# Norm sums in the producing stage, conditioning slots between stages and a split output projection, in a two-layer mixer kernel on one core

**Trace summary.** The page is one execution under the profiler, slowest core; times in us unless marked ns, Lnnn a source line. Parts: engine busy times, 40 slices in busy tenths (PEclk is TensorE's granted clock), DMA queues, the critical chain, the costliest instruction groups (busy, mean ns, idle before and its releaser), DMA issues. The chain is left out here.

```text
span 2077.6 us, 34244 instructions
## 1 busy us (share of the span) xinstructions
PE 1755.0 (84%) x13776; PEld 1510.0 (73%) x13776; DVE 776.6 (37%) x1075; ACT 671.5 (32%) x985; POOL 116.8 (6%) x241
## 2 busy tenths in 40 slices
PE   4899997965547799999799995978997677879998
PEld 3899996953335599999699993965444334579998
DVE  0534345332224333433544342410007555154443
ACT  1333324343331233332433323440016433043322
POOL 0000000012310000000000000011210122000000
PEclk8899998986756999999799995986997878989999
DMA  9666542444920466666244343342425355234430
GB/s 402 257 269 269 207 162 88 157 150 172 346 75 24 166 280 243 257 249 264 88 156 163 138 156 119 126 182 86 139 79 207 101 172 179 76 118 163 150 134 26
DMA packets 70370, 352.88 MB, mean 170 GB/s; under 512 B 11455, under 2 KB 34767, under 8 KB 54256
## 3 DMA queue, kind: packets, MB, share of 16 engines
q1 hardware_dynamic: 58992, 317.51, 40.4%
q0 software_dynamic: 11264, 33.76, 5.1%
HBM read 341.46 MB, written 18.03 MB: 173 GB/s over the span
## 5 line engine op out<-in xcount | busy, mean ns | idle before, releaser
L419 DVE TENSOR_TENSOR sb_Wlow<-sb_ring,sb_Whigh 128x2048 fp32r<-128x2048 f32 x136 | 311.6, 2293 | 292.0 <-ACT sb_Whigh L416 292.0
L416 ACT ACTIVATE sb_Whigh<-sb_ring 128x2048 fp32r<-128x2048 f32 x136 | 259.7, 1911 | 195.6 <-PE PS L499 195.6
L499 PE MATMUL PS<-sb_Hhigh,sb_Whigh 128*128 128x320 f32 x1408 | 244.7, 317 | 24.2 <-DVE sb_Wlow L419 12.7
L499 PEld LDWEIGHTS PS<-sb_Hhigh,sb_Whigh 128*128 128x128 f32 x1408 | 218.3, 192 | 32.0 <-issue 17.2
L499 PE MATMUL PS<-sb_Hlow,sb_Whigh 128*128 128x320 f32 x1408 | 240.9, 314 | 0.0
L499 PE MATMUL PS<-sb_Hhigh,sb_Wlow 128*128 128x320 f32 x1408 | 237.7, 311 | 0.0
L499 PEld LDWEIGHTS PS<-sb_Hlow,sb_Whigh 128*128 128x128 f32 x1408 | 217.8, 190 | 1.5
L499 PEld LDWEIGHTS PS<-sb_Hhigh,sb_Wlow 128*128 128x128 f32 x1408 | 216.5, 190 | 0.0
L590 ACT ACTIVATE sb_S<-PS 128x320 f32<-128x320 f32 x88 | 38.6, 439 | 444.9 <-PE PS L499 444.9
L633 DVE TENSOR_TENSOR sb_S<-sb_S,PS 128x320 f32<-128x320 f32 x88 | 42.9, 488 | 281.6 <-ACT sb_S L590 281.6
L499 PE MATMUL PS<-sb_Ghigh,sb_Whigh 128*128 128x320 f32 x704 | 119.2, 310 | 0.0
(11 more groups left out here) (427 smaller groups left out, 1989.5 us busy)
## 6 DMA issues: line engine op xcount, KB each, us to landing
sb_ring<-w_slots SPq DMA_DIRECT2D x119, 2048.0 KB, 7.9
sb_s_K<-sb_kT SPq DMA_DIRECT2D x32, 256.0 KB, 6.2
sb_s_K<-sb_kT POOLq DMA_DIRECT2D x32, 256.0 KB, 5.7
sb_s_V<-sb_v SPq DMA_DIRECT2D x32, 256.0 KB
sb_s_V<-sb_v POOLq DMA_DIRECT2D x32, 256.0 KB, 5.3
sb_KS<-slc_kT SPq DMA_DIRECT2D x64, 128.0 KB, 2.1
sb_C<-cmp_k POOLq DMA_DIRECT2D x32, 128.0 KB, 2.7
sb_C<-cmp_k SPq DMA_DIRECT2D x32, 128.0 KB, 2.5
```

What stands on the lines that cost most here:

```text
L416: nc.scalar.activation(Ws[0][:, b], columns, ACT.Copy).then_inc(high_done.sem, 1)
L419: nc.vector.tensor_tensor(Ws[1][:, b], columns, Ws[0][:, b], ALU.subtract).then_inc(low_done.sem, 1)
L499: mm = nc.tensor.matmul(to, Ws[w][:, b, q % KT, i, :], ins[x][:, q, :], start=(first and a == 0 and q == tiles[0]), stop=(last and a == 2 ...
```

**Starting point.**

| What | Value |
|---|---|
| Profiled execution, its time | 2079.15 us |
| Profiled execution, its span | 2077.6 us |
| Mean granted TensorE clock | 0.89 of full |
| PE busy | 1755.0 us, 84% of the span |
| VectorE busy, ScalarE busy | 776.6 us, 671.5 us |
| HBM traffic over the span | 173 GB/s |
| Conditioning matmuls (L271), 36 slots | 79.3 us busy |
| First 64 us: DMA busy share, GB/s | 0.97, 406 |
| 820 to 900 us (second FFN): DMA busy share, GB/s | 0.65, 256 |
| 1250 to 1300 us: PE busy, granted clock | 29.11 us, 0.54 |
| Last output projection matmul (L678) starts at | 1816.1 us |
| Final store of 1.3 MB (L2678) issued at; span ends | 2071.41 us; 2077.6 us |

**Computes.**

```python
def rms(x, g):
    y = xf * lax.rsqrt(jnp.mean(xf * xf, axis=-1, keepdims=True) + EPS)
    return (y * g)
def modulate(x, g, shift, scale):
    return rms(x, g) * (1 + scale) + shift
def swiglu(h, w_in, w_out):                    # w_in 1024 x 5632, w_out 2816 x 1024
    a, b = jnp.split(h @ w_in, 2, axis=-1)
    return (jax.nn.silu(a) * b) @ w_out
def trunk(x, c, past, ...):
    for li in range(2):
        mod = (jax.nn.silu(c) @ ada_w[li] + ada_b[li]).reshape(B, 9, 1, 1024)
        h = modulate(x, norm_g[li, 0], mod[:, 0], mod[:, 1])
        x = x + 0.5 * mod[:, 2] * swiglu(h, ffn_w_in[li, 0], ffn_w_out[li, 0])
        h = modulate(x, norm_g[li, 1], mod[:, 3], mod[:, 4])
        if li % 2 == 0:
            out, st = even_mixer(h, ...)       # stick-breaking attention, gated linear attention, @ w_out
        else:
            out, st = odd_mixer(h, ...)        # compressed, selected and window attention, bias by distance, @ w_out
        x = x + mod[:, 5] * out
        h = modulate(x, norm_g[li, 2], mod[:, 6], mod[:, 7])
        x = x + 0.5 * mod[:, 8] * swiglu(h, ffn_w_in[li, 1], ffn_w_out[li, 1])
```

**Change tried.** It alters the borders between the stages, the order of the slots, and the output projections.

- The stage that produces the residual squares its tiles and adds the squares as each pair is gated; the last tile (tile 7) is left over, and the next stage gates and squares it. The next stage then has two matmuls for the sum.
- The producing stage also loads the table for logarithm and exponential and makes the high part of the next stage's first weights.
- The first stage takes four conditioning slots. Two stand at the head of each of five stages (both input projections and the last three FFNs), ten between the slots of the first FFN, twelve between those of the second. The host order of the slots is kept; a list maps the order of the ring to it.
- The first slot of a stage is multiplied pass by pass, so that products with high parts come before those that need low parts.
- The output projections split weights and inputs and multiply in three fp32r passes.
- The block that builds the bias tables goes: its row table is made in the first stage, the prompt's table (16 matmul groups, a store of it) is no longer made, and the prompt's bias is read from the row table by 32 transfers of 8 partitions in place of 2 of 128. The side loads of the mixers are issued within the projection.
- The result is stored pair by pair in the last FFN. Loads of the table for logarithm and exponential are also placed ahead in three places of the mixers.

```diff
+ADA_FIRST = 2 * D // 512
...
+ADA_PLAN = {(0, 0): ([], [(0, c) for c in (4, 5, 6, 7, 8, 9, 12, 13, 14, 15)]),
+            (0, 1): ([(0, 16), (0, 17)], [(1, c) for c in (0, 1, 2, 3, 6, 7, 8, 9, 12, 13, 14, 15)]),
+            (1, 0): ([(1, 4), (1, 5)], []),
+            (1, 1): ([(1, 16), (1, 17)], [])}
+PROJECT_FILL = [[(0, 10), (0, 11)], [(1, 10), (1, 11)]]
+
...
+                  for kind, k in ffn_slots(fill, inner)]
+    first = order.index(stages[0][2])
+    order[first - 1], order[first] = order[first], order[first - 1]
+    return order
+
+
...
-        def first_ada_stage(n0):
...
+        def first_ada_stage(after):
...
                     for a in range(ADA_FIRST):
-                        ada_products(pe, n0, 0, a, a)
+                        ada_products(pe, 0, 0, a if a < ADA_FIRST - 1 else ADA_FIRST, a)
+                        if a == 0:
+                            distances()
...
+                    act.dma_start(one_hot[:], io["one_hot"]).then_inc(table_in.sem, 16)
                     for a in range(ADA_FIRST):
                         ada_copy(act, a)
+                        if a == 0:
+                            act.wait_ge(summed.sem, summed.at(1))
+                            nc.scalar.activation(F[:], PS[:, 0:3, :].rearrange("p a n -> p (a n)")[:, 0:NDIST],
+                                                 ACT.Copy).then_inc(act_step.sem, 1)
+                            act.wait_ge(act_step.sem, act_step.at(1))
+                            act.dma_start(io["bias_rows"], F[:]).then_inc(loads.sem, 16)
+                            for pair in range(3):
+                                nc.scalar.activation(H[:, 2 * pair:2 * pair + 2, :], X[:, 2 * pair:2 * pair + 2, :],
+                                                     ACT.Square).then_inc(squared.sem, 1)
+                            nc.scalar.activation(H[:, TOP - 1, :], X[:, TOP - 1, :], ACT.Square).then_inc(squared.sem, 1)
+                            nc.scalar.activation(H[:, TOP, :], X[:, TOP, :], ACT.Square).then_inc(squared.sem, 2)
+                        if a == ADA_FIRST - 2:
+                            next_high(act, after, 0)
...
-        def squares(act):
-            for c in range(SQUARES):
-                nc.scalar.activation(H[:, 2 * c:2 * c + 2, :], X[:, 2 * c:2 * c + 2, :], ACT.Square)\
-                    .then_inc(squared.sem, 1)
-
-        def sum_squares(dve):
-
-            dve.wait_ge(squared.sem, squared.at(1))
-            for c in range(1, SQUARES):
-                dve.wait_ge(squared.sem, squared.at(c + 1))
-                nc.vector.tensor_tensor(H[:, 0:2, :], H[:, 0:2, :], H[:, 2 * c:2 * c + 2, :], ALU.add)\
-                    .then_inc(tiles_summed.sem, 1)
-                dve.wait_ge(tiles_summed.sem, tiles_summed.at(c))
-
-        def norm_pe(pe):
-            pe.wait_ge(tiles_summed.sem, tiles_summed.at(SQUARES - 1))
-            for k in range(2):
-                mm = nc.tensor.matmul(PS[:, NORM_BANK, 0:NT], ones[:], H[:, k, :], start=(k == 0), stop=(k == 1))
-            mm.then_inc(summed.sem, 1)
-
-        def norm_deviation(act):
+            act_step.close(1)
+            pool_step.close(1)
+            summed.close(1)
+            loads.close(16)
+            table_in.close(32)
+
+
+
...
+        def square_pair(act, pair, past, gate_at):
+
+            act.wait_ge(gate_ready.sem, gate_ready.at(gate_at + 3 * pair + 3))
+            nc.scalar.activation(H[:, 2 * pair:2 * pair + 2, :], X[:, 2 * pair:2 * pair + 2, :], ACT.Square)\
+                .then_inc(squared.sem, 1)
...
+        def add_squares(dve, n, past):
+
+            to, other, there = [(slice(0, 2), slice(2, 4), 2), (slice(0, 2), slice(4, 6), 3), (0, 1, 3), (0, 6, 4)][n]
+            dve.wait_ge(squared.sem, squared.at(past * SQUARES + there))
+            if n:
+                dve.wait_ge(tiles_summed.sem, tiles_summed.at(past * SUMS + n))
+            nc.vector.tensor_tensor(H[:, to, :], H[:, to, :], H[:, other, :], ALU.add).then_inc(tiles_summed.sem, 1)
+
...
+        def add_tile(dve, layer, i, k, bank, gate_at, read_at):
+
+            mod, m = mods[layer], k - 6
+            nc.vector.scalar_tensor_tensor(out=X[:, k, 0:NPR], in0=PS[:, bank, 0:NPR], scalar=mod[:, i, k, 0:1],
+                                           in1=X[:, k, 0:NPR], op0=ALU.mult, op1=ALU.add).then_inc(gate_ready.sem, 1)
...
+        def next_high(act, after, pieces):
+
+            n, columns = after
+            nc.scalar.preload_act_table_set("natural_log_exp_and_others")
+            act.wait_ge(landed[n % RING].sem, 16 * (n // RING + 1))
+            if pieces:
+                act.wait_ge(unit_done.sem, unit_done.at(pieces - 1))
+            piece_high(act, 0, columns(n, 0))
+
+
+
+        def head_pe(pe, n0, fill):
+            if fill:
+                ada_products(pe, n0, 0, 0, 0)
+            pe.wait_ge(tiles_summed.sem, tiles_summed.at(SUMS))
+            nc.tensor.matmul(PS[:, NORM_BANK, 0:NT], ones[:], H[:, 0, :], start=True, stop=False)
+            pe.wait_ge(squared.sem, squared.at(SQUARES))
+            nc.tensor.matmul(PS[:, NORM_BANK, 0:NT], ones[:], H[:, TOP, :], start=False, stop=True).then_inc(summed.sem, 1)
+            for a in range(1, len(fill)):
+                ada_products(pe, n0, 0, a, a)
+
+        def head_slot(pe, Hs, fill):
+
+            def part(m, w, x, first, last):
+                for k in range(KT):
+                    if m == w == x == 0:
+                        pe.wait_ge(h_ready.sem, h_ready.at(k + 1))
+                    if m == 0 and x == 1:
+                        pe.wait_ge(h_low.sem, h_low.at(k + 1))
+                    for i in range(2):
+                        mm = nc.tensor.matmul(PS[:, 2 * m + i, 0:NT], Ws[w][:, m, k, i, :], Hs[x][:, k, 0:NT],
+                                              start=(first and k == 0), stop=(last and k == KT - 1),
+                                              skip_group_check=True)
+                return mm
+            pe.wait_ge(high_done.sem, high_done.at(1))
+            part(0, 0, 0, True, False)
+            pe.wait_ge(low_done.sem, low_done.at(1))
+            part(0, 1, 0, False, False)
+            if fill:
+                ada_turn(pe, len(fill) - 1)
+            pe.wait_ge(high_done.sem, high_done.at(2))
+            part(1, 0, 0, True, False)
+            part(0, 0, 1, False, True).then_inc(unit_done.sem, 1)
+            part(1, 0, 1, False, False)
+            pe.wait_ge(low_done.sem, low_done.at(2))
+            part(1, 1, 0, False, True).then_inc(unit_done.sem, 1)
+
+        def head_act(act, layer, i, Hs, fill, finish):
+            if finish is not None:
+                act.wait_ge(gate_ready.sem, gate_ready.at(GATES - 1))
+                nc.scalar.activation(H[:, TOP, 0:NPR], X[:, TOP, 0:NPR], ACT.Square).then_inc(squared.sem, 1)
+                act.wait_ge(gate_ready.sem, gate_ready.at(GATES))
+                nc.scalar.activation(H[:, TOP, NPR:NT], X[:, TOP, NPR:NT], ACT.Square).then_inc(squared.sem, 1)
+            if fill:
+                ada_copy(act, 0)
             act.wait_ge(summed.sem, summed.at(1))
             nc.scalar.activation(rstd[:], PS[:, NORM_BANK, 0:NT], ACT.Ln, scale=1.0 / D, bias=eps[:, 0:1])\
                 .then_inc(variance.sem, 1)
             act.wait_ge(variance.sem, variance.at(1))
             nc.scalar.activation(rstd[:], rstd[:], ACT.Exp, scale=-0.5).then_inc(deviation.sem, 1)
...
+        def head_dve(dve, layer, i, Hs, fill, finish, pieces, step):
+
+            def low(m):
+                dve.wait_ge(high_done.sem, high_done.at(m + 1))
+                piece_low(dve, m, pieces[m])
+            if finish is not None:
+                add_tile(dve, finish[0], finish[1], TOP, finish[2], 0, 0)
+            low(0)
+            dve.wait_ge(summed.sem, summed.at(1))
+            part = H[:, :, NPR:NT].rearrange("p k (b l) -> p k b l", l=LS)
+            step(nc.vector.tensor_tensor(part, X[:, :, NPR:NT].rearrange("p k (b l) -> p k b l", l=LS),
+                                         per_seq(gains[layer], i), ALU.mult))
             dve.wait_ge(deviation.sem, deviation.at(1))
...
+                    if after is None:
+                        for pair in range(KT // 2):
+                            sp.wait_ge(gate_ready.sem, gate_ready.at(gate_at + 3 * pair + 3))
+                            store(sp, io["yT"][:, 2 * pair:2 * pair + 2, :], X[:, 2 * pair:2 * pair + 2, :])
+                        sp.wait_ge(stored.sem, stored.at(16 * (KT // 2)))
...
+                            elif after is not None:
+                                o = p - UNITS
+                                if o in (2 * OUT_GROUPS - 1, 2 * OUT_GROUPS):
+                                    square_pair(act, o - 2 * OUT_GROUPS + 1, past, gate_at)
+                                elif p == PIECES - 2:
+                                    next_high(act, after, PIECES)
+                                    square_pair(act, 2, past, gate_at)
```

(138 more changed lines are left out.)

651 lines of the change are left out of this document (337 added, 314 removed).

**Effect.** Faster: a run takes 7.3% less time than it did.

The changed kernel takes 1925.9 us (median of 4 runs, 1915.9 to 1933.72) against 2078.84 us before (2068.37 to 2079.63): ratio 0.9269, 95% interval 0.9224 to 0.9315, so 153 us less.

What follows compares the result with a forecast made beforehand. The prediction held that TensorE sets the pace inside an FFN and that most of what the change removes lies on the path that sets the end. Savings of 127 us less 12 gave 1963 us, range 1935 to 1998.

Steps and rivals of the forecast that it cites:

- the main mechanism: Whole kernel: the change acts where TensorE idles or does work that need not lie there, mostly on the end-setting path.
- the saving in the four other borders: Norm borders other than the odd projection's: 15 us read ahead of the last FFN, about 9 us expected each, 25 us saved.
- the even mixer, which it put at nothing: Even mixer: no term of the 127 us sum names this stage.
- Start, 20 us saved: Ahead of the first product: it begins near 44 us instead of 64.00 us, 20 us saved.
- Odd projection's border, 39 us saved: Last FFN product to first odd projection product: 48 us, 20.6 of them table matmuls, falls to about 9 us.
- the even projection's extra load block about 4 more: Border to the even projection: its extra load block gives about 4 us beyond the four borders' 25 us.
- Conditioning slots inside FFNs, 28 to 22, 16 us saved: Inside FFNs: conditioning slots fall from 28 to 22 at about 2.6 us each, 16 us saved.
- Output projections, 10 us saved: Output projections: 72.2 us becomes 58 us for 384 matmuls at 0.150 us, less some waiting for the split.
- final store, 3 us: End of the kernel: the final store overlaps, 3 us saved.
- Less time at the low clock after shorter gaps and earlier table loads: 10 us: No stage named: shorter gaps and earlier table loads leave less time at the low clock, 10 us saved.
- 12 us taken off for the small bias transfers and longer borders: Against the savings: 12 us for the 32 small bias transfers and borders longer than counted.
- the allowance: The 12 us taken off the 127 us sum of savings to reach 1963 us.

**Why the prediction was too small.**

The forecast was 1963 us, from a sum of 127 us less 12 for what might go wrong; 1925.9 us came, below the range. The direction and the main mechanism were right. **The main cause of the measured outcome is that TensorE loses far less time between the stages:** from the last product of one stage to the first of the next it took 17.4, 28.7, 15.7, 48.2 and 15.4 us and now takes 7.0, 6.8, 7.0, 7.0 and 6.8 us, 90.8 of the 145.5 us between the two profiled spans, with 18.5 us more ahead of the very first product. With the bias table's block alone put back ahead of the odd projection, that border went from 7.0 to 38.8 us and the kernel from 1925.9 to 1958.4 us. Two steps of the forecast failed, both of them too small: the saving in the four other borders, and the even mixer, which it put at nothing.

Point by point:

- *Start, 20 us saved, with two slots fewer to land and the norm's sum already done:* 18.5 us. The size is right, but fewer slots are the small part of it: the last conditioning slot of the first stage could be multiplied from 34.96 us where it was 38.22 us, 3.3 us earlier. From there to the first product it took 25.8 us and now takes 10.5, and these 15.3 us are what the norm's sum, the weights' high part made ahead, the new order of the first slot and the two conditioning slots that no longer stand there give together; no run separates them.
- *Odd projection's border, 39 us saved:* 41.2 us. Right; 31.8 of them are the bias table's block, the rest the row table made there, the norm and the gate.
- *"At about 9 us each, four borders give 25 us, the even projection's extra load block about 4 more":* **this is the first step that failed.** The four gave 49.6 us, 20.6 more than the 29 forecast. It took 15 us, read ahead of the last FFN, for all four. The border ahead of the second FFN was 28.7 us, since four conditioning slots stood there, with waits for each one's turn; it gave 21.9 us alone. The account of the kernel before has the same slip: it puts all eighteen slots of that FFN between its products, where the code puts four ahead and fourteen between. And each border came out at 7 us, not 9.
- *Conditioning slots inside FFNs, 28 to 22, 16 us saved:* with the four slots counted rightly, 24 to 22. The two FFNs that hold them gave 5.2 us, 10.8 less than forecast. This undoes about half of the error in the borders, since the four slots counted wrongly in one place are those missing in the other. That slots come nearly free in a border was shown: with the two of the even projection's border moved between products, the border fell by 0.7 us and the first FFN grew by 4.2 us.
- *Output projections, 10 us saved; final store, 3 us:* 11.1 and 3.8 us.
- *"Less time at the low clock after shorter gaps and earlier table loads: 10 us":* this lumped two things and left out where the second one acts, **which is the second step that failed.** The two projections and the third and last FFN, whose matmuls number the same as before, gave 14.0 us. The views by window of the start of the third FFN, before and after (start and end, us, busy us and instructions of PE, PEld, DVE, ACT, POOL, granted clock, DMA share, GB/s), show the clock at its lower level of 0.50, with 28 matmuls in 9.3 us, and now at full:

```profile
1011.71:1021.00 9.29, 9.29 (x28) 7.79 (x29) 7.93 (x15) 5.75 (x9) 0.00 (x0) 0.50 0.09 18
```

```profile
923.34:933.00 9.66, 9.04 (x56) 8.22 (x57) 9.29 (x22) 6.41 (x11) 0.00 (x0) 1.00 0.75 318
```

  Table loads fell from 46 to 17, and those did most in a stage that the forecast did not look at: the even mixer, with 21 loads before and 2 after, went from 230.7 to 217.9 us. One line that loads the joint table in the kernel before took 11.5 us from that mixer and 16 us from the whole; taking the placed loads out of the changed kernel put the mixer back at 229.5 us. Two parts of that mixer vary from kernel to kernel (last section), but in all four kernels of these two comparisons both ran at the slower of the two clocks found for them (0.70 to 0.73 and 0.51 to 0.53), so that variation is not what the comparisons show.
- *12 us taken off for the small bias transfers and longer borders:* the odd mixer grew by 11.0 us. With the bias read by 2 transfers in place of 32, its rows mirrored, that mixer took 403.2 us in place of 416.7. The borders took nothing back: that the 12 us came out so nearly is in part luck.

The sum ahead of the allowance was short by some 30 us: 20.6 in the four borders less 10.8 in the slots miscounted, 13 in the even mixer, the rest in small terms. Neither of the two failed steps alone, 10 us net and 13 us, takes 1963 us below the lower edge of the range, 1935 us; together with the small terms they do (1933 us). That accounts for the 145.5 us between the profiled spans; the medians lie 7 us further apart, since the changed kernel was profiled in the slowest of its four runs. Of the title's parts, norm sums in the producing stage are worth about a tenth by themselves: with the squares back in the consuming stage each border grew by 2.6 to 2.9 us, 13.6 us in all.

The Trainium skill, "ScalarE: Activation LUTs", section "Table sets: the hidden batching unit", says that one set holds both exponential and logarithm, so that one after the other needs a single load. In this kernel that held only where the set was loaded by name: the kernel before loaded a table at nearly every turn from one function to the other, and 22 loads remained in place of 46 once the set was named ahead of each norm. The same page of the Trainium skill, section "What ACT_TABLE_LOAD costs", gives about 1283 ns for a load and about 1380 ns more for a drain. The trace agrees on the first (1.28 us); the load starts 0.02 us behind the activation before it and the next activation 0.01 us behind the load, so the second is not seen here.

What was not tried: the first weights' high part made ahead and the normed input made in halves, which share the rest of each border's gain with the last tile's gate. In the border ahead of the third FFN 8.7 us went, of which 2.6 are the squares and 1.6 the table loads, each by its own run; the remaining 4.5 us were not split. Over all five borders, the block (31.8 us), the squares (13.6 us) and the table loads (8.0 us) make 53.4 of the 90.8 us, each put back alone; for the other 37 us, in which the two conditioning slots fewer ahead of the second FFN also lie, the causes are argued and not shown.

**What to carry to other kernels.**

Read every border between stages by itself before a saving is multiplied by their number: five borders that looked alike were between 15 and 48 us, and two of them held work of their own. Work that must be done somewhere was nearly free here where the critical engine waits for a chain (two conditioning slots cost 0.7 us there and 4.2 us between products), and it can keep the clock up besides: with one slot taken out of the border ahead of the third FFN, that FFN began at a granted clock of 0.62 in place of 1.00 and took 2.8 us longer. When a table, a buffer or a queue is set for one stage, look also at what the next stages find there: one named table load shortened a mixer that the change did not mean, and thirty-two small transfers lengthened another.

**What the runs showed of the hardware.**

The even mixer's time is not one number. With the same code in that mixer it took 217.9, 214.2, 214.1, 209.1 and 204.8 us in five profiled kernels. Its first part, the stick-breaking attention of the prompt, took either about 42 us at a mean granted clock of 0.73 or 37 us at 0.84, and its last part, the linear attention, either about 57 us at 0.51 or 47 us at 0.63. The views by window of the last part (start and end, us, busy us and instructions of PE, PEld, DVE, ACT, POOL, granted clock, DMA share, GB/s) show it: first the changed kernel, then the one with 2 bias transfers in place of 32, over the same stretch of time (the part ends 14 us sooner there).

```profile
560.00:580.00 20.00, 12.97 (x72) 10.33 (x76) 5.34 (x12) 5.82 (x9) 0.00 (x0) 0.50 0.00 1
580.00:600.00 20.00, 16.26 (x108) 13.93 (x102) 12.49 (x28) 1.52 (x4) 0.00 (x0) 0.50 0.00 0
```

```profile
560.00:580.00 20.00, 12.26 (x81) 9.55 (x80) 7.80 (x20) 4.67 (x7) 0.00 (x0) 0.50 0.00 1
580.00:600.00 20.00, 15.57 (x108) 11.09 (x108) 14.30 (x24) 5.74 (x7) 0.00 (x0) 0.89 0.00 0
```

With TensorE busy 12 to 16 of each 20 us, the granted clock stays at 0.50 (1.2 GHz) in one run and rises in the other. No run shows what decides between the two. The four runs of the changed kernel go with their clock as well, from 1915.9 us at a mean granted clock of 0.931 to 1933.72 us at 0.917. So a difference of 10 us between two kernels is read from the stage that was changed, not from the whole.
